# An mLSTM layer with its keys first, its decays in one pass and its weight loads on a second queue

**Profile.** How to read it: one execution, slowest core, us unless ns; L and a number is a source line. 1 busy time by engine, 2 the same in 40 slices (tenths; PEclk the granted TensorE clock), 3 DMA queues, 4 the chain that set the end, 5 groups by cost and what they waited for, 6 DMA issues and landing times.

```text
span 849.4 us, 9558 instructions; the slowest of 8 cores (844.4 to 849.4 us)
## 1 busy us (share of the span) xinstructions
PE 806.4 (95%) x3583; PEld 650.2 (77%) x3583; DVE 559.8 (66%) x698; ACT 467.4 (55%) x636; POOL 7.9 (1%) x23
## 2 busy tenths in 40 slices
PE   6999999999999999979999798999999998879995
PEld 5888888888888888868888696788778887656663
DVE  5574444444443232248479678999889998778997
ACT  6442222222222222235555658888888888778685
POOL 0000000000000000010000001000000000000000
PEclk9999999999999999989999999999999999989999
DMA  8423222222224332223366959999999999999992
GB/s 227 155 86 113 90 88 96 96 99 100 100 87 125 101 98 86 100 75 100 127 196 199 299 184 325 319 338 320 341 318 338 326 337 324 333 329 336 325 340 74
DMA packets 50798, 170.94 MB, mean 201 GB/s; under 512 B 5432, under 2 KB 8760, under 8 KB 50752
## 3 DMA queue, kind: packets, MB, share of 16 engines
q1 hardware_dynamic: 50752, 170.33, 61.0%
HBM read 170.05 MB, written 0.26 MB: 201 GB/s over the span
## 4 chain that ended last, share of the span: by engine, by line
PE 81%; DVE 9%; ACT 4%; issue 2%; DMA 2%; SPq 0%; DVEq 0%; ACTq 0%
PE ps L1591 72%; PE ps L1597 3%; DVE w_lo L1077 2%; PE ps L1886 2%; ACT w_hi L675 1%; DMA raw<-stream 1%; PE ps L1715 1%; PE ps L1904 1%; DVE tail_lo L1077 1%; PE ps L1704 1%; DVE xt L1400 1%; DVE tb L1216 1%; DVE m_q L1216 1%; ACT fold L935 0%; PE ps L1626 0%
## 5 line engine op out<-in xcount | busy, mean ns | idle before, releaser
L1077 DVE TENSOR_TENSOR w_lo<-raw,w_hi 128x1024 fp32r<-128x1024 f32 (+1 forms) x114 | 135.0, 1204 | 83.8 <-ACT w_hi L675 82.8
L1591 PE MATMUL ps<-x_hi,w_hi 128*128 128x512 f32 x392 | 154.2, 393 | 6.9 <-DVE x_lo L1104 6.8
L675 ACT ACTIVATE w_hi<-raw 128x1024 fp32r<-128x1024 f32 (+1 forms) x114 | 115.6, 1037 | 78.8 <-PE ps L1591 69.2
L1591 PE MATMUL ps<-x_lo,w_hi 128*128 128x512 f32 x392 | 153.5, 392 | 0.0
L1591 PE MATMUL ps<-x_hi,w_lo 128*128 128x512 f32 x392 | 153.5, 392 | 0.0
L1591 PEld LDWEIGHTS ps<-x_hi,w_hi 128*128 128x128 f32 x392 | 74.3, 189 | 22.5 <-issue 7.3
L1591 PEld LDWEIGHTS ps<-x_lo,w_hi 128*128 128x128 f32 x392 | 74.2, 189 | 15.7
L1591 PEld LDWEIGHTS ps<-x_hi,w_lo 128*128 128x128 f32 x392 | 74.3, 190 | 15.5
L1591 PE MATMUL ps<-w_hi,xs_hi 128*128 128x512 f32 (+1 forms) x180 | 74.1, 412 | 6.8 <-DVE w_lo L1077 5.0
L1591 PE MATMUL ps<-w_hi,xs_lo 128*128 128x512 f32 (+1 forms) x180 | 71.3, 396 | 0.0
L1591 PE MATMUL ps<-w_lo,xs_hi 128*128 128x512 f32 (+1 forms) x180 | 71.2, 396 | 0.0
(11 more groups left out here) (282 smaller groups left out, 1457.7 us busy)
## 6 DMA issues: line engine op xcount, KB each, us to landing
raw<-stream SPq DMA_DIRECT2D x69, 512.0 KB, 11.4
deep_mix<-stream SPq DMA_DIRECT2D x54, 512.0 KB, 18.0
raw<-gate_up SPq DMA_DIRECT2D x41, 512.0 KB, 4.1
deep_x<-stream SPq DMA_DIRECT2D x36, 512.0 KB, 16.2
deep_x_hi<-stream SPq DMA_DIRECT2D x36, 512.0 KB, 17.1
deep_x_lo<-stream SPq DMA_DIRECT2D x36, 512.0 KB, 17.3
spare<-stream SPq DMA_DIRECT2D x18, 512.0 KB, 17.1
raw<-down SPq DMA_DIRECT2D x16, 512.0 KB, 3.9
```

Source lines behind the costliest of these rows:

```text
L675: act.activation(hi[:, at, cols], src[:, cols], ACT.Copy).then_inc(hi_split, 1)
L1077: dve.tensor_tensor(lo[:, at, cols], src[:, cols], hi[:, at, cols].bitcast(F32), ALU.subtract).then_inc(lo_split, 1)
L1591: ins = pe.matmul(dst, lhs, rhs, start=start and n == 0, stop=stop and n == 2)
```

**Starting point.**

| what | us |
|---|---|
| timed runs, slowest core | 855.46, 858.73 and 914.87 (median 858.73) |
| span of the profiled execution (core 7; the cores lie between 844.4 and 849.4) | 849.4 |
| PE busy | 806.4 (95%) |
| DVE busy | 559.8 (66%) |
| ACT busy | 467.4 (55%) |
| POOL busy | 7.9 (1%) |
| HBM read | 170.05 MB, 201 GB/s over the span |

**Task.**

```python
def mlstm_mixer(h, w_in, conv_w, conv_b, gate_b, head_g, w_out):
    proj = h @ w_in                                  # queries, keys | values | output gate | gates i, f
    qk, v, o, g = jnp.split(proj, ...)
    q, k = jnp.split(silu(causal_conv(qk, conv_w, conv_b)), 2, axis=-1)
    k = k * (A_DQK ** -0.5)
    g = GATE_CAP * jnp.tanh((g + gate_b) / GATE_CAP)
    i_pre, f_pre = jnp.split(g, 2, axis=-1)
    b = cumsum(log_sigmoid(f_pre))
    # carried from chunk to chunk; written out over all tokens s <= t it is
    # dmat[t, s] = exp(b[t] - b[s] + i[s] - m[t])
    # num = (q k^T * dmat) v ;  den = row sums of (q k^T * dmat)
    out = num / max(|den|, exp(-m))
    hs = rmsnorm_by_head(out) * head_g * sigmoid(o)
    return hs @ w_out
```

**Change tried.** The order of the units becomes keys, gates, queries, values (0 to 3), values (4 to 7), output gate, output projection. The four key tiles are accumulated together, and four units have to be split before the first matmul. The gate unit gets split buffers of its own. The keys are kept once, and scores read half of the partitions. Each decay is one exponential on ACT that reads the row maxima from PSUM and adds the column term as its bias: 32 of 128 columns instead of four sums and four exponentials of 1024. Scores are written over the decays. Scores of all heads and the values of heads 0 to 3 come ahead of the output gate, the values of heads 4 to 7 behind it. The mixer's own units after the fourth are loaded from GpSimd's queue; SP's queue goes on with the deep units, two of which have a new place that is free when the mixer begins. The first 24 deep units stay 24.

```diff
-M_V0, M_GATE, M_Q, M_K, M_V1, M_O, M_OUT, M_UNITS = 0, 4, 5, 9, 13, 17, 25, 33
+M_K, M_GATE, M_Q, M_V0, M_V1, M_O, M_OUT, M_UNITS = 0, 4, 5, 9, 13, 17, 25, 33
+IN_STREAM = [9, 10, 11, 12, 4, 5, 6, 7, 8, 0, 1, 2, 3] + list(range(13, 33))
...
-V_BANKS = (4, 5, 2, 3)
-K_BANKS = (2, 3, 0, 1)
-XTOK_BANK = 0
+V_BANKS = (0, 1, 2, 3)
+K_BANKS = (0, 1, 2, 3)
+XTOK_BANK = 4
 PO_BANK = (5, 4)
-Q_TURN = (4, 5)
-ACOL_BANK = 0
-OG_BANK = (7, 2, 3)
+Q_BANK = 4
+ACOL_BANK = 4
+SCORE_BANK = 4
+NUM_BANK = (6, 7, 4)
+O_BANK = 2
+OG_BANK = (5, 2, 3)
...
-X_ROOM, X_HI_ROOM, X_LO_ROOM, SPARE, KEYS_ROOM, DECAY_ROOM, RAW_ROOM = range(7)
-FIRST_LAP = [(X_ROOM, n) for n in range(RING)]
-FIRST_LAP += [(X_HI_ROOM, 0), (X_LO_ROOM, 0), (SPARE, 0), (SPARE, 1)]
-FIRST_LAP += [(room, n) for n in range(1, RING) for room in (X_HI_ROOM, X_LO_ROOM)]
-FIRST_LAP += [(KEYS_ROOM, n) for n in range(4)] + [(DECAY_ROOM, n) for n in range(4, 6)]
+EARLY_ROOM, X_ROOM, X_HI_ROOM, X_LO_ROOM, SPARE, KEYS_ROOM, DECAY_ROOM, RAW_ROOM = range(8)
+FIRST_LAP = [(EARLY_ROOM, n) for n in range(2)]
+FIRST_LAP += [(X_ROOM, n) for n in range(RING)]
+FIRST_LAP += [(SPARE, 0), (SPARE, 1)]
+FIRST_LAP += [(room, n) for n in range(3) for room in (X_HI_ROOM, X_LO_ROOM)]
+FIRST_LAP += [(X_HI_ROOM, 3), (X_LO_ROOM, 3)]
+FIRST_LAP += [(KEYS_ROOM, n) for n in range(2, 4)] + [(DECAY_ROOM, n) for n in range(4, 6)]
...
-                m_k = [sb(f"m_k{par}", [P, KT // 2, T], F32, mix) for par in range(2)]
-                m_e = sb("m_e", [P, TT, HEADS, TQ], F32, mix)
+                sb("early_room", [P, 2, UNIT], F32, mix)
+                m_k = sb("m_k", [P, KT // 2, T], F32, mix)
+                with ExitStack() as use:
+                    m_e = sb("m_e", [P, HEADS, TT, TQ], F32, use)
+                with ExitStack() as use:
+                    sb("rows_room", [P, 2, UNIT], F32, use)
+                    gate_hi = sb("gate_hi", [P, 1, UNIT], F32R, use)
+                    gate_lo = sb("gate_lo", [P, 1, UNIT], F32R, use)
...
+            if u == B_M + M_GATE:
+                return (gate_hi, gate_lo), 0
+            return (w_hi, w_lo), (u - 1 if u > B_M + M_GATE else u) % RING
+        def free_after(u):
+            if u == B_M + M_GATE:
+                return B_M
+            return u - RING if B_M + M_GATE < u <= B_M + M_GATE + RING else u - RING + 1
...
+                    if room == EARLY_ROOM:
+                        sp.wait_ge(unit_used, B_M)
...
-                        sp.wait_ge(k_conved, KT // 2)
+                        sp.wait_ge(gates_done, 2)
+                        sp.wait_ge(k_read, KT // 2)
                     elif room == KEYS_ROOM:
                         sp.wait_ge(s_ready, HEADS)
                     elif room == DECAY_ROOM:
-                        sp.wait_ge(sc_done, HEADS)
+                        sp.wait_ge(num_done, 2 * n - 6)
...
-            for u in range(B_M, B_DEEP):
-                if u == B_M + M_GATE + 4:
-                    sp.wait_ge(unit_used, B_M)
-                    sp.dma_start(pads[:, :, :], pads_d).then_inc(pads_landed, 16)
-                    load_gain(0)
-                    load_gain(1)
-                if u == B_M + M_V1:
-                    load_lap(0, 4)
-                if u == B_M + M_O + 3:
-                    load_lap(4, 8)
-                if u == B_M + M_O + 4:
-                    load_lap(8, 10)
-                if u == B_M + M_O + 6:
-                    load_lap(10, 12)
-                if u == B_M + M_O + 7:
-                    load_lap(12, 14)
-                load_unit(u, stream[u - B_M])
-            load_lap(14, DEEP)
+            for u in range(B_M, B_M + RING):
+                load_unit(u, stream[IN_STREAM[u - B_M]])
+            sp.wait_ge(unit_used, B_M)
+            sp.dma_start(pads[:, :, :], pads_d).then_inc(pads_landed, 16)
+            load_lap(0, 2)
+            load_gain(0)
+            load_gain(1)
+            load_lap(2, DEEP)
...
+            def load_own(u):
+                slot, landed, _ = slot_of(u)
+                pool.wait_ge(lo_split, u - RING + 1)
+                pool.dma_start(slot, stream[IN_STREAM[u - B_M]]).then_inc(landed, 16)
             pool.wait_ge(selected, 2)
+            for u in range(B_M + RING, B_M + 2 * RING - 1):
+                load_own(u)
...
+            for u in range(B_M + 2 * RING - 1, B_DEEP):
+                load_own(u)
...
             def keep_v(half, tt):
                 act.wait_ge(unit_used, B_M + (M_V0 if half == 0 else M_V1) + 4)
+                act.wait_ge(k_silu, KT // 2)
...
+                act.activation(m_k[:, c, :], k_conv[:, c, :], ACT.Silu).then_inc(k_silu, 1)
+            def decay(h, st):
+                tops = ps[:, 6 + h // 4, h % 4 * TQ:(h % 4 + 1) * TQ]
+                at = st * HEADS + h
+                return act.activation(m_e[:, h, st, :], tops, ACT.Exp, bias=acol[:, at:at + 1])
+            def diagonals():
+                act.wait_ge(acol_ready, 1)
+                act.wait_ge(max_ready, 1)
+                act.activation(floor[:, :], ps[:, ACOL_BANK, TT * HEADS:TT * HEADS + HEADS],
+                               ACT.Exp).then_inc(floor_ready, 1)
+                for h in range(HEADS):
+                    ins = decay(h, TT - 1)
+                ins.then_inc(e_diag, 1)
+            def decays(h):
+                for st in range(TT - 1):
+                    ins = decay(h, st)
+                ins.then_inc(e_exp, 1)
...
+                split_hi(ub + M_Q + 3)
+                gate_logs()
+                split_hi(ub + M_V0)
+                keep_q()
+                split_hi(ub + M_V0 + 1)
+                act.wait_ge(gates_done, 1)
+                act.activation(m_max_hi[:, :], m_max[:, :], ACT.Copy).then_inc(max_hi, 1)
+                conv_silu(0)
+                split_hi(ub + M_V0 + 2)
+                conv_silu(1)
+                split_hi(ub + M_V0 + 3)
+                act.activation(xs_hi[:, :, :], x_hi[:, :, LAST].bitcast(F32), ACT.Copy).then_inc(o_input_hi, 1)
+                conv_silu(2)
+                conv_silu(3)
+                split_hi(ub + M_V1)
+                diagonals()
+                for h in range(4):
+                    decays(h)
+                for tt in range(TT):
+                    keep_v(0, tt)
+                act.activation(m_v[:, :, :, DV:DV1], ones[:, 0:TT * HEADS].rearrange("p (a h c) -> p a h c", a=TT, c=1),
+                               ACT.Copy).then_inc(v_ones, 1)
+                split_hi(ub + M_V1 + 1)
+                for h in range(4, HEADS):
+                    decays(h)
+                split_hi(ub + M_V1 + 2)
+                act.wait_ge(q_conved, 1)
+                act.activation(m_q[:, :, :], m_q[:, :, :], ACT.Silu).then_inc(q_silu, 1)
+                split_hi(ub + M_V1 + 3)
+                for n in range(3):
+                    split_hi(ub + M_O + n)
+                for tt in (2, 3, 0, 1):
+                    keep_v(1, tt)
+                split_hi(ub + M_O + 3)
+                head_squares(0)
...
-            def decay_args():
+            def keep_acol():
                 dve.wait_ge(acol_sum, 1)
                 dve.tensor_copy(acol[:, :], ps[:, ACOL_BANK, 0:TT * HEADS]).then_inc(acol_ready, 1)
-                dve.wait_ge(acol_ready, 1)
-                dve.wait_ge(max_ready, 1)
-                tops = ps[:, 6:8, :].rearrange("p a (h t) -> p (a h) t", t=TQ)
-                for st in range(TT):
-                    a = acol[:, st * HEADS:(st + 1) * HEADS].unsqueeze(2).to_broadcast([P, HEADS, TQ])
-                    dve.tensor_tensor(m_e[:, st, :, :], tops, a, ALU.add).then_inc(e_arg, 1)
...
+                e = m_e[:, h, :, :]
+                dve.scalar_tensor_tensor(out=e, in0=ps[:, SCORE_BANK + h % 2, :].rearrange("p (s t) -> p s t", t=TQ),
+                                         scalar=DQK ** -0.5, in1=e, op0=ALU.mult, op1=ALU.mult).then_inc(sc_done, 1)
...
+                dve.wait_ge(rs_ready, 2)
+                keep_k(0)
+                keep_k(1)
                 dve.wait_ge(unit_used, ub + M_GATE + 1)
-                dve.wait_ge(rs_ready, 2)
                 dve.tensor_tensor(rows[0:40, 5, :], ps[0:40, 6, :], rs[0:40, :], ALU.mult).then_inc(gate_z, 1)
-                for u in range(M_Q, M_OUT):
-                    if u == M_O + 3:
-                        scores(0)
-                        scores(1)
-                    split_lo(ub + u + 3)
-                    if u == M_K:
-                        read_queries()
-                    if M_K <= u < M_V1:
-                        k_tile(u - M_K)
-                    if u == M_K:
-                        gates()
-                    if u == M_K + 3:
-                        dve.wait_ge(max_hi, 1)
-                        dve.tensor_tensor(m_max_lo[:, :], m_max[:, :], m_max_hi[:, :].bitcast(F32),
-                                          ALU.subtract).then_inc(max_lo, 1)
-                    if u == M_V1:
```

(160 more changed lines are left out.)

163 lines of the change are left out of this document (64 added, 99 removed).

**Effect.** The kernel now needs 0.84% more time.

The changed kernel took 863.44 us (median of 5 runs, 861.72 to 864.90) against 858.73 us before (5 runs). Runs in a disturbed state, here two of before (905.36 and 914.87 us), are left out of every comparison. The ratio is 1.0084, 95% interval 1.0066 to 1.0103, so the change makes the kernel about 7 us slower.

What follows compares the result with a forecast made beforehand. PE was taken to set the pace (busy 94.78 of 95.00 us between 380 and 475 us), with one hole at 475 to 488 us. Terms -4.6 - 1 + 3 + 1 - 1.5 gave about -3 us: 855 us, likely 846 to 865.

Steps and rivals of the forecast that it cites:

- the largest term of the sum: In the mixer, own units on GpSimd's queue and scores ahead of the output gate: minus 4.6 us, minus 1 us slowed clock.
- PE's one hole: Between 475 and 488 us, PE busy 8.44 of 13 us; expected to go, minus 4.6 us and about 1 us slowed clock.
- Both halves of the values share four PSUM banks: At the mixer's values, PE must wait for ACT's four reads, 2.7 us; plus 3 us with the hand-over.
- 32 small exponentials on ACT hold back the scores: In the mixer's decays, about 8.8 us of ACT work may hold back the scores: plus 1 us.
- Deep units that arrive earlier: After the mixer, where PE's largest wait for split weights was 3.2 us, they can give 1 to 2 us.
- The named way to a slower kernel: In the mixer, own units landing as late as 10 us beside deep ones; PE waits 10 us more, 867 us; no separate chance.
- exponentials in front of the splits: Part of the way to 867 us: ACT's exponentials sit in front of the own units' splits; no size of its own.

**Why the prediction was wrong.**

The forecast was 855 us, a gain of about 3 us; the kernel became about 7 us slower (ratio 1.0084). The time of 863.44 us lies just inside the range of 846 to 865, but the sign is wrong. The step that failed is the largest term of the sum, the gain of 5.6 us from a second queue and from scores computed earlier.

**Main cause.** The mixer's own weight units were moved to GpSimd's queue, and SP's queue then issued the deep units, which are weights of the layers behind the mixer and needed much later, as soon as their places were free. The two queues took about equal shares of the DMA engines (47.2% and 43.4% of the time between 479 and 501 us, slowest core), and own units needed at once took 9.2 us to land there (median of the four issued between 484 and 494 us). With the own units back on SP's queue, ahead of the last deep units, the loss fell from 0.84% to 0.43%; the second queue alone, put into the old kernel, cost 0.61%. A smaller second cause is that both halves of the values use the same four banks: with the wait made bank by bank as well, 0.19% was left.

**What is left.** No run isolates the last 0.19% (1.6 us), but the traces name a candidate that the forecast left out. Between output gate and output projection the first three heads are gated and scaled (ACT, DVE), turned (PE) and rounded into two parts (ACT, DVE). The new order puts the values of the last heads ahead of the turn of the first gated heads, so PE has no work left beside the rounding of these heads: it stands 1.4 us there on every core, in all kernels with the new order but one (2.9 to 4.4 us where a part of the heads' chain had been moved ahead of the splits), and on no core before. The wait for the first gated heads, 0.7 to 2.4 us even with one queue and banks taken one by one and none before, may come in part from the same change of place. Giving PE work in these two places was not tried.

**The second queue, with the scores ahead of the output gate, closes PE's one hole: minus 4.6 us, and 1 us of slowed clock.** This step failed. In the kernel before, PE waited 4.6 us for an own unit that took 10.45 us to land behind deep units. The forecast took the second queue as a way for own units to pass the deep ones. But it also took away the order that had kept six deep units behind the last own unit. The hole reappeared at the same work: 2.2 us for split weights of the output gate, then 3.1 us for the first gated heads (slowest core), and after it a granted clock of 0.66 over 505 to 515 us. The size was taken too high too: 4.6 us was the slowest core's wait, and the others had 1.3 to 3.3 us in that place, part of it for scores. Holding ten deep units until the last own unit had landed, with the queue unchanged, brought the landing of own units back: for units issued between 479 and 501 us it took 7.7 us in the changed kernel, 5.2 us on GpSimd's queue alone and 5.0 us on SP's (each the median over the eight cores of the core's median). So it is the crowding that makes own units late, and not the engine that issues them. That the crowding by itself is the whole of the lost time is not shown: with the deep units held, PE's wait for split weights went from 0.6 to 2.8 us down to 0.3 us or less, but the kernel's time stayed at a ratio of 1.0092.

**Both halves of the values share four PSUM banks: plus 3 us.** Right in mechanism and nearly in size: PE waited 2.5 us for ACT's four reads on every core. Missed was the clock: in five of eight cores the granted clock fell after this wait, to 0.52 to 0.61 in one window of 3 us. Making the wait 0.9 us took the ratio from 1.0043 to 1.0019 (intervals 1.0027 to 1.0060 and 1.0008 to 1.0029).

**32 small exponentials on ACT hold back the scores: plus 1 us.** Nearly nothing. They took ACT 8.5 us in all, as estimated (8.8 us), but PE's wait on scored decays was 0.2 us.

**Deep units that arrive earlier: minus 1.5 us behind the mixer.** Wrong. That part took 331.8 us before and 332 to 333 us in nearly all runs, and 332.7 us even when half of the later bytes were not loaded. The forecast had rested on 3.2 us in which PE waited there for split weights. That is the sum of five waits, the longest 1.5 us, and most cores had the same 3.2 us with half loads, so these waits are not for transfers. Earlier transfers had nothing to give; issuing them earlier is what crowded the mixer. In the changed kernel's own profile the part was even longer, 334.9 us, with 2.3 to 12.7 us of waits of ACT for transfers; a kernel with the same order of loads, only with a part of the heads' chain moved ahead of the projection's splits, had 332.8 us.

**The named way to a slower kernel.** It was own units landing as late as 10 us beside deep units, and it happened: 9 us transfers, at a cost of 7 us and not the 10 us given for it (the 867 us put beside it is only 8 us above 858.73). Its other half, exponentials in front of the splits, didn't. It had been taken as a rival and not as a term of the sum, although the diff itself showed that only their places hold the deep units back any more.

Open: with ten deep units held until the last own landing the mixer ended nearly as early as with one queue (519.0 and 518.5 us, one profile each), and yet the ratio was 1.0092 and not 1.0043. ACT waited longer for transfers behind the mixer (23.0 us over the eight cores, against 4.7), but with one queue and banks taken one by one this sum was 17.2 us at a ratio of 1.0019, so it doesn't explain the difference.

**What to carry to other kernels.**

A queue in program order is also a priority: when urgent and early transfers are put on two queues, ask what then holds the early ones back, and look for the stretch in which their places come free just as the urgent ones are wanted. A transfer that is early by 40 us is worth nothing unless some engine waits for it; read the waits of the later stage before moving it forward, the longest of them and not only their sum. When work moves away from between two dependent steps, ask what the engine has left to do between them: here it was 1.4 us of nothing. When two uses of a PSUM bank come to stand back to back, wait for each bank alone, and count the slow clock behind a wait of some 2.5 us as part of its price.

**What the runs showed of the hardware.**

A wait of 2.5 us between dense matmuls was enough for the granted clock to fall, but not always: over 449 to 458 us, five of the eight cores of the changed kernel had windows of 3 us at 0.52 to 0.91 after the same wait, and three stayed at 1.00. Five of the other kernels had the same wait of 2.5 us, and the clock fell behind it in 23 of their 40 cores, to 0.50 to 0.71 in the lowest window. A wait of 0.9 us at the same place left all eight cores at 1.00. A window at 0.52 is PE at the lower of its two levels, 1.2 of 2.4 GHz, for nearly its whole length; the values between come from windows that hold some of each. The Trainium skill, page "TensorE: Matmul & The Clock Gate", section "What's actually happening", describes the clock as having just these two states in the kernels it measured; the 9 matmuls in 3 us at 0.52, against 15 at 1.00 (core 4, with and without the wait of 2.5 us), agree with it.

GpSimd was busy 0.53 us for each issue of 512 KB, against 0.33 us for single issues on SP. With no deep units beside them its transfers landed hardly later than SP's: medians of 4.7 to 6.4 us over the eight cores (5.2 in the middle) against 4.5 to 5.3 us (5.0), for own units issued between 479 and 501 us.

The second queue made the cores of one execution more unequal in the kernel before. From the fastest to the slowest core it was 8.9 to 14.3 us in its four executions, and 5.2 to 8.2 us in the seven executions without it that were run beside them.
